# Grouping the output matmuls of gated linear attention by head parity, and moving one unit of the weight split ahead of two evacuations

### Which function is being tuned?

```python
proj = rmsnorm_2(x, norm1_g) @ w_in      # q, k, v, r, a_low, u_pool, gate_gla, gate_pool
q_dec = qc * exp(b) * GLA_DK ** -0.5
k_dec = kc * exp(-b)
scores = where(causal, q_dec @ k_dec.T, 0)            # within a chunk
o_intra = scores @ vc
k_end = kc * exp(b_last - b)
inc = k_end.T @ vc                                    # per chunk
state = decay * state + inc                           # s_prev: the state ahead of a chunk
o = o_intra + q_dec @ s_prev
u_pool -> pooled over windows 2, 4, 8, 16 -> @ pool_w # the other branch
```

### Which lines change?

TensorE's output matmuls are written with the head parity as the outermost loop instead of the innermost, with the same 40 matmuls. ScalarE splits unit 7 and copies the second half of `UP` before it waits for the transposes and copies `KET`. VectorE makes the low part of unit 7 before it masks the scores and chains the states, instead of after.

```diff
--- before.py
+++ after.py
@@ -1033,20 +1033,19 @@
 
             pe.wait_ge(st_sb, 2)
             pe.wait_ge(states_ready, 3)
-            for tt in range(TT):
-                chunks = [2 * tt + c for c in range(2) if 2 * tt + c > 0]
-                for f in range(2):
-                    o = [psum[:, b, (2 * tt + f) * P:(2 * tt + f + 1) * P] for b in (1, 4)]
-                    for odd in range(2):
+            for odd in range(2):
+                base = HD * odd
+                for tt in range(TT):
+                    for f in range(2):
                         h = 2 * f + odd
-                        mm(o[odd], ST[:, tt, h, :], V[:, tt, h * P:(h + 1) * P], start=True, stop=False)
-                    for n in chunks:
-                        for odd in range(2):
-                            rows_of = slice(odd * HD, (odd + 1) * HD)
-                            last = mm(o[odd], QZ[rows_of, f, tt, n % 2, :], SS[rows_of, n - 1, f, odd * P:(odd + 1) * P],
+                        o = psum[:, (1, 4)[odd], (2 * tt + f) * P:(2 * tt + f + 1) * P]
+                        chunks = [2 * tt + c for c in range(2) if 2 * tt + c > 0]
+                        mm(o, ST[:, tt, h, :], V[:, tt, h * P:(h + 1) * P], start=True, stop=False)
+                        for n in chunks:
+                            last = mm(o, QZ[base:base + HD, f, tt, n % 2, :],
+                                      SS[base:base + HD, n - 1, f, odd * P:(odd + 1) * P],
                                       start=False, stop=n == chunks[-1])
-                            if (tt, f, n) == (TT - 1, 1, chunks[-1]):
-                                last.then_inc(o_done, 1)
+                last.then_inc(o_done, 1)
             gla_unit(7, 7)
             for j in range(4):
                 gla_unit(8 + j, (2, 3, 0, 5)[j])
@@ -1582,14 +1581,12 @@
                     nc.scalar.activation(KE[:, f, a:b], BC[:, f, a:b], ACT.Exp, bias=BC[:, f, b - 1:b], scale=-1.0)
                 last = nc.scalar.activation(DEC[:, f, :], BC[:, f, GLA_CHUNK - 1:S:GLA_CHUNK], ACT.Exp)
             last.then_inc(exps_done, 1)
-            split_hi(act, U_GLA + 6)
-            act.wait_ge(unit_used, U_GLA + 5)
-            copy(UP[:, 0:2, PAD:PAD + S], proj_bank(6)).then_inc(pool_in, 1)
+            for j in range(2):
+                split_hi(act, U_GLA + 6 + j)
+                act.wait_ge(unit_used, U_GLA + 5 + j)
+                copy(UP[:, 2 * j:2 * j + 2, PAD:PAD + S], proj_bank(6 + j)).then_inc(pool_in, 1)
             act.wait_ge(kend_tr, 1)
             copy(KET, proj_bank(0)).then_inc(kend_sb, 1)
-            act.wait_ge(unit_used, U_GLA + 6)
-            copy(UP[:, 2:4, PAD:PAD + S], proj_bank(7)).then_inc(pool_in, 1)
-            split_hi(act, U_GLA + 7)
             split_hi(act, U_GLA + 8)
             act.wait_ge(o_done, 2)
             mean_squares(9, [psum[:, b, n * P:(n + 1) * P] for b in (1, 4) for n in range(4)])
@@ -2113,6 +2110,7 @@
             tt_op(KDE, proj_bank(1), ENB, MUL)
             tt_op(KEND, proj_bank(1), KE, MUL).then_inc(g_dve, 1)
             split_lo(dve, U_GLA + 6)
+            split_lo(dve, U_GLA + 7)
             mask = btri.bitcast(i32).unsqueeze(1).to_broadcast([P, 2, P])
             for odd in range(2):
                 dve.wait_ge(st_done, odd + 1)
@@ -2130,7 +2128,6 @@
                         last = stt(SS[:, n, f, :], SS[:, n - 1, f, :], DEC[:, f, n:n + 1], inc, MUL, ADD)
                 last.then_inc(states_ready, 1)
                 dve.wait_ge(states_ready, n + 1)
-            split_lo(dve, U_GLA + 7)
             split_lo(dve, U_GLA + 8)
             add_eps(9)
             roots_ready(9)
```

### Where does the old version spend its time?

The page is one execution under the profiler, slowest core; times in us unless marked ns, Lnnn a source line. Parts: engine busy times, 40 slices in busy tenths (PEclk is TensorE's granted clock), DMA queues, the critical chain, the costliest instruction groups (busy, mean ns, idle before and its releaser), DMA issues.

```text
span 718.4 us, 11453 instructions
## 1 busy us (share of the span) xinstructions
PE 662.3 (92%) x4595; PEld 510.6 (71%) x4595; DVE 334.7 (47%) x583; ACT 302.0 (42%) x511; POOL 78.8 (11%) x58
## 2 busy tenths in 40 slices
PE   6999999899999999998999999999899987767684
PEld 6887865699999999986999999975544433223232
DVE  3145442655666666577554563757522221111113
ACT  3244453645544454455564544425343332222223
POOL 0000000133333333321003000000000000000000
PEclk9999999999999999999999999999999999999998
DMA  8951223454544555541453439567999999999994
GB/s 344 422 214 67 101 75 118 153 197 158 195 177 175 182 194 199 186 175 63 166 170 132 169 132 409 177 227 321 396 423 421 420 421 420 422 422 421 421 421 197
DMA packets 25390, 181.41 MB, mean 253 GB/s; under 512 B 2816, under 2 KB 3072, under 8 KB 3840
## 3 DMA queue, kind: packets, MB, share of 16 engines
q1 hardware_dynamic: 25200, 180.69, 64.7%
q10 hardware_dynamic: 144, 0.07, 0.0%
HBM read 179.70 MB, written 1.05 MB: 252 GB/s over the span
## 4 chain that ended last, share of the span: by engine, by line
PE 67%; DMA 19%; DVE 8%; ACT 3%; issue 1%; POOL 1%; ACTq 0%; SPq 0%; DVEq 0%; POOLq 0%
PE psum L918 40%; DMA more_units<-units_in 11%; PE psum L606 4%; DMA small_units<-units_in 4%; DMA ring<-units_in 4%; PE psum L713 3%; PE psum L1154 3%; PE psum L614 3%; DVE ffn_w_low L473 2%; PE psum L1178 2%; PE psum L1161 2%; PE psum L1170 2%; ACT ffn_w_high L468 1%; DVE arena L2040 1%; PE psum L681 1%
## 5 line engine op out<-in xcount | busy, mean ns | idle before, releaser
L473 DVE TENSOR_TENSOR ffn_w_low<-ring,ffn_w_high 128x2048 fp32r<-128x2048 f32 x57 | 135.3, 2373 | 114.7 <-ACT ffn_w_high L468 114.6
L468 ACT ACTIVATE ffn_w_high<-ring 128x2048 fp32r<-128x2048 f32 x56 | 107.2, 1914 | 139.2 <-PE psum L918 139.0
L918 PE MATMUL psum<-ht_high,ffn_w_high 128*128 128x256 f32 x576 | 163.8, 284 | 1.8 <-DVE ffn_w_low L473 1.1
L918 PE MATMUL psum<-ht_low,ffn_w_high 128*128 128x256 f32 x576 | 163.0, 283 | 0.0
L918 PE MATMUL psum<-ht_high,ffn_w_low 128*128 128x256 f32 x576 | 163.0, 283 | 0.0
L918 PEld LDWEIGHTS psum<-ht_high,ffn_w_high 128*128 128x128 f32 x576 | 110.4, 192 | 3.5 <-issue 1.6
L918 PEld LDWEIGHTS psum<-ht_low,ffn_w_high 128*128 128x128 f32 x576 | 110.5, 192 | 0.3
L918 PEld LDWEIGHTS psum<-ht_high,ffn_w_low 128*128 128x128 f32 x576 | 110.5, 192 | 0.0
L2359 DVE SCALAR_TENSOR_TENSOR weighted<-psum,arena,weighted 128x512 fp32r<-128x512 f32 x31 | 23.3, 751 | 119.4 <-ACT weighted L1680 119.4
L1372 ACT ACTIVATE arena<-psum 128x512 f32<-128x512 f32 (+6 forms) x64 | 34.1, 541 | 90.5 <-PE psum L1154 65.4
L1762 POOL TENSOR_TENSOR rstd<-ms,neghalf 128x1 f32<-128x1 f32 (+3 forms) x19 | 13.2, 696 | 470.9 <-DVE ms L1816 331.1
(11 more groups left out here) (351 smaller groups left out, 1011.0 us busy)
## 6 DMA issues: line engine op xcount, KB each, us to landing
ring<-units_in SPq DMA_DIRECT2D x99, 1024.0 KB, 4.8
more_units<-units_in SPq DMA_DIRECT2D x34, 1024.0 KB, 26.4
small_units<-units_in SPq DMA_DIRECT2D x10, 1024.0 KB, 25.9
early_unit<-units_in SPq DMA_DIRECT2D x5, 1024.0 KB, 26.5
HN<-units_in SPq DMA_DIRECT2D x5, 1024.0 KB, 26.8
features_unit<-units_in SPq DMA_DIRECT2D x4, 1024.0 KB, 25.0
X<-units_in SPq DMA_DIRECT2D x4, 1024.0 KB, 25.1
rows<-units_in SPq DMA_DIRECT2D x4, 1024.0 KB, 26.0
```

The source lines that it names most:

```text
L468: nc.scalar.activation(parts_slot(n)[0], w, ACT.Copy).then_inc(hi_ready, 1)
L473: nc.vector.tensor_tensor(l, ring[:, n % RING, :], h.bitcast(fp32), SUB).then_inc(lo_ready, 1)
L918: last = mm(o, l[a], r[b], start=start and (a, b) == pairs[0], stop=stop and (a, b) == pairs[-1])
```

### What were the times without the change?

| what | value |
| --- | --- |
| median of three runs | 720.38 us (719.55 to 720.49) |
| the profiled execution's own time | 720.49 us |
| span of its trace | 718.4 us |
| TensorE busy | 662.3 us (92%) |
| VectorE busy | 334.7 us (47%) |
| ScalarE busy | 302.0 us (42%) |
| GpSimd busy | 78.8 us (11%) |
| chain that ended last | PE 67%, DMA 19%, DVE 8%, ACT 3% |
| stretch from 373.70 to 382.60 us | TensorE busy 8.90 us of 8.90 |
| stretch from 382.60 to 387.40 us | TensorE busy 4.80 us of 4.80 |
| granted TensorE clock in both | 1.00 |

### Did it help?

The edit cost 0.67% of the run time.

The kernel with the change takes 724.64 us (724.12 to 725.63, 6 runs) against 719.83 us before (719.18 to 720.49, 6 runs): a ratio of 1.0067, 95% interval 1.0054 to 1.0081, which is 4.81 us slower. The forecast was 723.1 us with a range of 721.4 to 724.6 us; the direction was right, the size was not: 2.7 us more were forecast (723.1 - 720.38), and 4.81 us were measured.

What follows compares the result with a forecast made beforehand. TensorE was taken as the bound around the change, with no idle time to recover. ScalarE's order (1.8 us) plus the output block (1.0 us) gave 2.8 us more, so 723.1 us, range 721.4 to 724.6.

Steps and rivals of the forecast that it cites:

- second term of the sum: Output block: with parity outermost, 24 half-height matmuls use the same rows consecutively, adding 0.5 to 1.7 us, 1.0 taken.
- way to no slowdown: Same-row output matmuls keep 0.07 us, saving 0.6 us of switching; end loads absorb the wait: 719.8 us (within 0.2%: chance 0.15).
- ScalarE's order: Ahead of the increments: key copy comes after unit 7's split and the pooling copy, so TensorE waits 1.8 us.
- nothing would be absorbed: Expert stage's final weight loads start from slots this chain releases, so the 2.8 us shift reaches the end nearly whole.
- VectorE's move costs nothing: VectorE's low part of unit 7, about 2.3 us, delays masks and states, which still end some 3 us before unit 6.

### Why was the prediction right in direction and wrong in size?

**The main cause: the output block, 2.85 of the 4.8 us.** The change regrouped the 20 output products of the attention by head parity: 8 of full height (operands over all 128 rows) and 12 of half height (64 rows, 0 to 63 for even heads and 64 to 127 for odd ones). The block grew from 4.51 to 7.36 us on an engine that has no idle time there. With this regrouping alone the kernel took 722.48 us against 719.72 us. Two things add up in it, in nearly equal parts. They are told apart from the block's start to a mark some 80 us behind it, the first low part of weights that the chain waits for in the output projection: 84.36 us before and 87.21 us after.

- *Products on the same rows no longer overlap: 1.31 us.* With the parities outermost, but full-height and half-height products ordered so that the height changes 8 times, as often as before, the stretch took 85.67 us and the kernel 721.03 us. Two half-height products took 0.64 us on the same 64 rows and 0.42 us on different halves; four took 1.09 and 0.65 us. The Trainium skill, page "TensorEngine Tiling (Array Packing)", section "Key Properties", says that tiles of the array work independently and can load weights and multiply in parallel; the trace agrees, with those numbers.
- *The height of the operands changes 16 times instead of 8: 1.54 us* (87.21 - 85.67), 0.19 us for each change. Turned the other way, alternating parities with 4 changes instead of 8, the stretch took 83.56 us, 0.80 us less than before or 0.20 us for each, and the kernel 718.71 us against 719.72 us. The Trainium skill says in the same section of that page "Mode switching requires drain"; the trace agrees that a change costs time, with those numbers, and doesn't show by itself that it is a drain.

One rival was not run by itself: neighbours on different rows here also write different PSUM banks, and the change puts them in one bank. The traces speak against the bank. Two full-height products took 0.64 us in two banks before and 0.64 us in one bank with the mixed order above. And the six increments of the kernel before (half height, 256 columns, two records each) always change the bank from one to the next, while four of the six lie on rows 0 to 63. Late in them a record starts every 0.22 us (375.96, 376.17, 376.39, 376.60); by rows they need 4 x 2 x 0.22 = 1.76 us (estimate), by banks, two at a time, 6 x 0.22 = 1.32 us. They took 1.72 us in the chain.

An estimate from the rows puts both together: 0.22 us for each product, or for each pair on different row halves, and 0.20 us for each change of height. Inside the block that gives 14 x 0.22 + 7 x 0.20 = 4.5 us before, 20 x 0.22 + 15 x 0.20 = 7.4 us after, and 20 x 0.22 + 8 x 0.20 = 6.0 us and 14 x 0.22 + 4 x 0.20 = 3.9 us for the two mixed orders; measured 4.51, 7.36, 6.01 and 3.91 us. (Before and after, the last change falls behind the block, at the first product of unit 7.)

**The step that failed** is the second term of the sum. The prediction priced it as the lost overlap of the 12 half-height products only, 0.5 to 1.7 us with 1.0 taken, and left the full-height products at 0.16 us a record (each product shows as two records). Measured, the block grew by 2.85 us. The lost overlap was inside that range, at 1.3 us. What it left out was that the inner loop over parities had also paired the products of equal height, so that taking it out doubles the changes of height. The signs were in the trace before: two full-height products took 0.64 us, while the first two, which follow products of full height, took 0.45 us; and four half-height ones took 0.65 us where two took 0.42 us. Neither is proportional to the number, so a fixed cost of some 0.2 us stood at the head of each run. After, each full-height product stands alone and takes 0.42 us, 0.21 us a record. The prediction named a switching cost only in its way to no slowdown, as something between the row halves that the change would save; eight products that alternate between the halves took 1.09 us, as four of full height do, so no such cost shows. Two readings were loose and change nothing: the block before is 4.51 us by the chain, not 4.8, and the bounds 0.5 and 1.7 us come out of the 2.14 us that its 24 half-height records took, 0.09 us each, not of 0.08.

**ScalarE's order was sized right.** The prediction had the copy of the transposed keys behind the split of unit 7 and the pooling copy, and the increments of the states, which need it, 1.8 us later. Measured from the start of the transposes, the increments start 1.68 us later (3.20 instead of 1.52 us), and they take 1.99 instead of 1.89 us; by the chain, unit 6 starts 1.76 us later behind unit 5. With ScalarE's and VectorE's moves alone the kernel took 721.73 us against 719.72 us, 2.0 us more. The 0.10 us of longer increments was not foreseen.

**That nothing would be absorbed was right.** From the end of the block to the mark both traces have 79.85 us, and each part tried alone reached the end, though the kernel ends on weight loads. That these start from buffers which the delayed chain frees fits the trace, where the queue that issues them waits for TensorE's expert matmuls; no run tests it by itself.

**That VectorE's move costs nothing holds only beside ScalarE's.** With ScalarE's order put back and VectorE's kept, TensorE waited 0.50 us for the last state ahead of the outputs.

The range missed by 0.04 us at its top, and that flatters it: the prediction added to 720.38 us, the median of three executions, and over six the kernel before took 719.83 us. As a difference the range reached +4.2 us, the centre was +2.7 us, and +4.81 us were measured, so the centre was off by nearly half of the change. The traces, each of a single execution, hold 4.61 us of the 4.81 us; the other 0.2 us are below what the runs can assign.

### What carries over to other kernels?

Here the inner loop that alternated between rows 0 to 63 and 64 to 127 did two jobs: neighbours overlapped, and products of the same height stood together. Before such a loop is reordered, count both the neighbours on different rows and the changes of height; the better move was the opposite one, turning every second group round so that equal heights meet (718.71 us against 719.72 us, 0.80 us of it in the stretch of the block). On an engine that works ahead for several consumers, a copy that the bound engine waits for goes ahead of a 1.91 us preparation that isn't needed yet: before, the split of unit 7 ended at 377.1 us, and unit 7 began at 387.43 us.

### What was not expected of the hardware?

- A change between full-height and half-height operands costs about 0.2 us (0.19 and 0.20 us by two pairs of orders), with no wait for another engine in the block and a granted clock of 1.00.
- Eight half-height products that alternate between the row halves take 1.09 us, the time of four of full height, so a pair costs one product.
- In one execution of five of the kernel with ScalarE's order put back, the granted clock fell from 1.00 to about 0.5 (of the two levels, 2.4 and 1.2 GHz, the lower) from about 386 us until past 399 us, and that execution took 729.72 us where the other four took 722.94 to 723.79 us. TensorE had waited 0.50 us at 382.9 us and then worked through single products between changes of height. The kernel after has the same block and a longer wait, and kept 1.00 in its profiled execution, so what tips it stays open.
